# Four window lengths in place of two, and other blocks on the pairs of cores, in a hybrid decoder layer on eight cores

### What is the reference?

```python
xn = rms_norm(h, norm1_w); p = xn @ w_in          # all mixer streams and both gates
y_a = rwkv7_branch(...)   # state[t] = state[t-1]*w + sa*(kk*a) + v*k : needs every earlier token
y_b = mla_branch(...)     # keys and values of every earlier token
h = h + (sigmoid(g_a) * y_a + sigmoid(g_b) * y_b) @ w_out
# PEER: 8 heads x top 16 of 16384 experts, for each token
act = gelu(einsum("td,ted->te", x_blk, peer_u[idx]))
h = h + einsum("te,ted->td", g * act, peer_v[idx])
```

### Which lines change?

The programs become four, with windows of 128, 256, 384 and 512 tokens, chosen by the block's number divided by 2. Cores 0 to 7 hold the blocks 7, 0, 5, 2, 6, 1, 4, 3. Cores 0 and 4 thus run the window of 512, cores 2 and 6 that of 384, cores 3 and 7 that of 256, and cores 1 and 5 that of 128. Places that assumed 4 or 8 chunks are made general. The windows of 128 and 256 are paced.

```diff
--- before.py
+++ after.py
@@ -291,7 +291,7 @@
 
 
     NX, LAG = (len(LEVELS) - 2) * GR, 2
-    GATE_PIECES = (1, 1, 0, 0, 0, 2, 2, 0) if NCH == 8 else (2, 2, 3, 3)
+    GATE_PIECES = {8: (1, 1, 0, 0, 0, 2, 2, 0), 6: (1, 1, 0, 0, 3, 0), 2: (3, 3, 2, 2, 2, 2), 4: (2, 2, 3, 3)}[NCH]
     V_STEPS, V_OUT_STEPS = (12, 15, 17, 19)[:TT], (13, 16, 18, 20)[:TT]
 
     with nc.Block() as block:
@@ -418,7 +418,10 @@
             sp.wait_ge(k_done, PAIRS)
             sp.wait_ge(v_done, TT)
             for f in range(4, KT):
-                sp.wait_ge(sa_done, f - 3)
+                if f - 3 <= NCH:
+                    sp.wait_ge(sa_done, f - 3)
+                else:
+                    sp.wait_ge(s_scored, f - 3)
                 gate_load(f)
             sp.dma_start(k.x_own, io["x_own"]).then_inc(up_ld, 16)
             for j in range(RT):
@@ -875,7 +878,7 @@
             pieces = iter(range(2 * KT))
             for c in range(NCH):
 
-                pe.wait_ge(tf_out, c * RT // GP + 1)
+                pe.wait_ge(tf_out, (c * RT + RT - 1) // GP + 1)
                 if c == 0:
                     pe.wait_ge(x_out, NX + GR)
                 if c:
@@ -901,9 +904,13 @@
                 for _ in range(GATE_PIECES[c]):
                     gate_piece(next(pieces))
             for c in range(NCH, PAIRS + 2):
+                if c < PAIRS:
+                    scores(c)
                 if c - 1 < PAIRS:
                     turn(c - 1)
                 values(c - 2)
+                for _ in range(GATE_PIECES[c] if c < len(GATE_PIECES) else 0):
+                    gate_piece(next(pieces))
             for n in pieces:
                 gate_piece(n)
 
@@ -998,7 +1005,11 @@
                 for t in range(len(QUARTER)):
                     act.activation(table[rope, t * QW:(t + 1) * QW], angle[QUARTER[t]], ACT.Sin)
                 for i in range(1, PAIRS):
-                    last = act.activation(table[QUARTER[i], own], angle[QUARTER[3], QW - C:], ACT.Sin)
+                    if QW < C:
+                        act.activation(table[QUARTER[i], WIN - C:WIN - QW], angle[QUARTER[2]], ACT.Sin)
+                        last = act.activation(table[QUARTER[i], WIN - QW:WIN], angle[QUARTER[3]], ACT.Sin)
+                    else:
+                        last = act.activation(table[QUARTER[i], own], angle[QUARTER[3], QW - C:], ACT.Sin)
                 last.then_inc(rope_ready, 1)
             act.wait_ge(mix_done, 1)
             act.activation(wa[0:64], wa[0:64], ACT.Tanh).then_inc(tw_ready, 1)
@@ -1116,10 +1127,15 @@
                 side_home(Mt[0], g, g + 1)
                 act.wait_ge(KV_done, g + 1)
                 act.activation(by_parity(group(KV, g)), two_banks(6), ACT.Copy).then_inc(KV_out, 1)
-                if g == GR - 1:
-                    act.activation(Vt_last[:, ::2], Vt[g % 2][:, GP - RT::2], ACT.Copy)
-                    act.activation(Vt_last[HALF[0], 1::2], Vt[g % 2][HALF[1], GP - RT + 1::2], ACT.Copy)
-                    act.activation(Vt_last[HALF[1], 1::2], Vt[g % 2][HALF[0], GP - RT + 1::2], ACT.Copy).then_inc(vlast_out, 1)
+                ends = (g + 1) * GP - LAST * RT
+                if ends > 0:
+                    new = min(ends, GP, RT)
+                    src, dst = Vt[g % 2][:, GP - new:], Vt_last[:, ends - new:ends]
+                    act.activation(dst[:, ::2], src[:, ::2], ACT.Copy)
+                    act.activation(dst[HALF[0], 1::2], src[HALF[1], 1::2], ACT.Copy)
+                    last = act.activation(dst[HALF[1], 1::2], src[HALF[0], 1::2], ACT.Copy)
+                    if g == GR - 1:
+                        last.then_inc(vlast_out, 1)
 
 
             def beside_inverse(n):
@@ -1503,8 +1519,10 @@
                     for j in range(RT):
                         last = dve.tensor_scalar(k.g[:, j], k.g[:, j], k.vec("rw_ln_w", j), None, ALU.mult)
                     last.then_inc(tail_dve, 1)
-            for j in range(LAST, PAIRS):
-                bottom(j)
+            for c in range(NCH, PAIRS + 1):
+                bottom(c - 1)
+                if c < PAIRS:
+                    top(c)
 
 
             def tail(ins):
@@ -1618,7 +1636,7 @@
     early = [k.view(kb, [2 * D]) for kb in (0, 8, 56, 64, 72, 80, 98, 138, 154.25, 178.25)]
     rows = early + [k.view(kb, [2 * D]) for kb in (106, 122, 90, 162.25, 114, 146.25, 130, 186.25, 170.25)]
     NROWS = len(rows)
-    paced = k.window < T
+    paced = k.window <= T // 2
     ps = k.ps
     fold = k.const("fold_twice")[:, 0:C]
     iota = k.const("iota").unsqueeze(1).unsqueeze(1)
@@ -1941,7 +1959,12 @@
 
 def chunk_of(core):
 
-    return core // 2 if core % 2 else NCORES // 2 + core // 2
+    return (7, 0, 5, 2, 6, 1, 4, 3)[core]
+
+
+def place_of(chunk):
+
+    return chunk // 2
 
 
 def core_inputs(inputs, core):
@@ -1952,7 +1975,7 @@
     window[:, T - end:] = x[:end].T
     where[:, T - end:] = positions[:, :end]
     x_own = x[end - C:end].reshape(C, 2, T).transpose(1, 0, 2).reshape(P, T)
-    return {"xT": window, "x_own": np.ascontiguousarray(x_own), "positions": where, "mask": core_mask(chunk_of(core)), "late": np.full((1, 1), chunk_of(core) >= NCORES // 2, np.int32)}
+    return {"xT": window, "x_own": np.ascontiguousarray(x_own), "positions": where, "mask": core_mask(chunk_of(core)), "place": np.full((1, 1), place_of(chunk_of(core)), np.int32)}
 
 
 ARENA_KB = 200.25
@@ -2018,12 +2041,20 @@
                     nc.all_engine_barrier()
 
         free = nc.snapshot_sems()
-        late = nc.values_load(io["late"], min_val=0, max_val=1)
-        with nc.If(late == 1):
-            program("late", T)
+        place = nc.values_load(io["place"], min_val=0, max_val=3)
+        with nc.If(place == 3):
+            program("four", 4 * P)
         nc.restore_sems(free)
         with nc.Else():
-            program("early", T // 2)
+            with nc.If(place == 2):
+                program("three", 3 * P)
+            nc.restore_sems(free)
+            with nc.Else():
+                with nc.If(place == 1):
+                    program("two", 2 * P)
+                nc.restore_sems(free)
+                with nc.Else():
+                    program("one", P)
 
 
 PHASES = [phase_trunk, phase_peer]
```

### What did one profiled run look like?

The page is one execution under the profiler, slowest core; times in us unless marked ns, Lnnn a source line. Parts: engine busy times, 40 slices in busy tenths (PEclk is TensorE's granted clock), DMA queues, the critical chain, the costliest instruction groups (busy, mean ns, idle before and its releaser), DMA issues. The chain is left out here.

```text
span 466.6 us, 9309 instructions; the slowest of 8 cores (460.6 to 466.6 us)
## 1 busy us (share of the span) xinstructions
PE 357.4 (77%) x3778; PEld 163.7 (35%) x3778; DVE 301.9 (65%) x664; ACT 149.8 (32%) x331; POOL 120.1 (26%) x135
## 2 busy tenths in 40 slices
PE   7798988988899598989989776408755767677663
PEld 2445433458656465545444342202110111111111
DVE  3588868976864587366551179999965555555452
ACT  4369696344557555412120121211100000000000
POOL 2870000001289100000000017616764433340000
PEclk9999999998999889999999799558997565655657
DMA  6915333311452331078799999999999999999991
GB/s 236 280 47 196 123 104 105 109 44 51 93 166 49 93 93 49 14 169 181 247 324 332 331 323 358 371 406 379 405 390 405 386 408 383 401 376 385 348 345 43
DMA packets 20847, 111.35 MB, mean 239 GB/s; under 512 B 2624, under 2 KB 3008, under 8 KB 10688
## 3 DMA queue, kind: packets, MB, share of 16 engines
q0 software_dynamic: 9504, 67.11, 37.4%
q1 hardware_dynamic: 10880, 43.37, 31.0%
q10 hardware_dynamic: 416, 0.23, 0.2%
HBM read 110.24 MB, written 0.26 MB: 237 GB/s over the span
## 5 line engine op out<-in xcount | busy, mean ns | idle before, releaser
L1710 PE MATMUL ps<-arena 128*64 128x512 f32 x256 | 99.8, 872 | 60.5 <-DVE arena L1841 58.6
L1848 DVE CUSTOM_DVE_ANT_0 arena<-arena 128x1024 f32<-128x1024 f32 x64 | 78.4, 1225 | 53.0 <-DMA arena<-in_peer_uv_dram,arena 52.8
L1875 POOL DMA_INDIRECT arena<-in_peer_uv_dram,arena x62 | 64.4, 1039 | 187.2 <-DVE arena L1797 124.6
L1710 PEld LDWEIGHTS ps<-arena 128*64 128x64 f32 x256 | 18.9, 176 | 142.2 <-issue 142.2
L1750 ACT ACTIVATE arena<-arena 128x1 f32<-128x1 f32 x64 | 13.0, 203 | 134.2 <-DVE arena L1848 129.6
L481 PE MATMUL ps<-arena 128*128 128x65 f16 (+2 forms) x408 | 50.1, 281 | 5.2 <-DVE arena L1218 5.2
L1585 POOL TENSOR_TENSOR arena<-arena,consts 128x512 f32<-128x512 f32 x20 | 25.8, 1328 | 90.9 <-PE ps L530 74.7
L481 PEld LDWEIGHTS ps<-arena 128*128 128x128 f16 (+1 forms) x408 | 25.7, 98 | 32.1 <-issue 7.9
L622 PE MATMUL ps<-arena 64*64 64x64 f32 x1152 | 23.9, 230 | 7.6 <-issue 5.4
L622 PEld LDWEIGHTS ps<-arena 64*64 64x64 f32 x1152 | 20.8, 142 | 20.9 <-issue 14.3
L1218 DVE SCALAR_TENSOR_TENSOR arena<-arena 128x1024 f16<-128x1024 f32 (+1 forms) x18 | 21.4, 1186 | 10.1 <-ACT arena L975 10.0
(11 more groups left out here) (332 smaller groups left out, 542.1 us busy)
## 6 DMA issues: line engine op xcount, KB each, us to landing
arena<-in_w_in_dram SPq DMA_DIRECT2D x18, 512.0 KB, 4.2
arena<-in_w_gate_dram SPq DMA_DIRECT2D x16, 512.0 KB, 5.5
arena<-in_w_q_dram SPq DMA_DIRECT2D x8, 1024.0 KB, 24.5
arena<-in_w_out_dram SPq DMA_DIRECT2D x8, 512.0 KB, 14.4
arena<-in_xT_dram SPq DMA_DIRECT2D x4, 512.0 KB, 5.9
arena<-in_mla_w_o_dram SPq DMA_DIRECT2D x4, 512.0 KB
arena<-in_rw_w_o_dram SPq DMA_DIRECT2D x4, 512.0 KB
arena<-in_peer_uv_dram,arena POOLq DMA_INDIRECT x66, 33.7
```

The lines of the kernel that those rows point to most:

```text
L1710: last = pe.matmul(ps[HALF[b], 5 + b], weights[:, j % 4], rows[s][:, D + b * T:D + (b + 1) * T], start=False, stop=j == PICKS - 1)
L1848: dve.tensor_tensor_reduce(junk, rows[s][:, 0:D], xrep, 1.0, 0.0, ALU.mult, ALU.add, dots[:, j:j + 1]).then_inc(dot_done, 1)
L1875: pool.indirect_dma_start(rows[s], None, io["peer_uv"], bass.IndirectOffsetOnAxis(ap=index[:, j:j + 1], axis=0)).then_inc(row_ld[s], 16)
```

### What were the times without the change?

| | before |
|---|---|
| time, median of 3 runs | 470.18 us (467.56 to 470.99) |
| profiled execution: its own time | 468.93 us |
| profiled execution: span of the slowest core (core 2) | 466.6 us |
| spans of all cores | 460.6 to 466.6 us |
| PE / DVE / ACT / POOL busy, core 2 | 77% / 65% / 32% / 26% |
| gathers, core 2 (queue q0) | 67.11 MB in 9504 packets |
| HBM read, core 2 | 110.24 MB |
| chain that ended last, core 2 | DMA 26%, DVE 9%, PE 4% |

### What happened to the run time?

The kernel now needs 2.0% more time.

The change makes the kernel slower: 480.37 us, median of 4 runs (476.56 to 481.06), against 469.93 us before (4 runs); the ratio is 1.020, with an interval of 1.016 to 1.024. The forecast was 463.0 us, faster. Some executions of any of these kernels fall into a slower state, with one die's cores at a lower granted clock: ratios and mean spans here leave them out (two of ten of the kernel with the 256 and 384 programs exchanged, its profiled one among them, and one of ten of the changed kernel with the pace of the 256 window lifted), medians and ranges of time do not.

The account below looks back on a forecast made before the run. The prediction took expert gathers, not arithmetic, to set a core's end where the change acts; gains of 2, 2 to 3 and 1 to 2 us were summed as 6 to 7, giving 463.0 us, range 454 to 469.

Parts of the forecast that it names:

- the pair of 384 and 256 "should end near 450, off the path": Cores 2, 3, 6, 7: larger core gathers about 30 us sooner, pair ends near 450 us, leaving two possible slowest cores.
- The second half of that step: The 256 core of the 384 and 256 pair: it too should end near 450 us, off the path.
- The first gather of the 128 core near 190 us: Neighbours of the 512 cores: window cut from 256 to 128 brings the first gather from 217 to about 190 us.
- That the two cores of a pair share bandwidth: Cores 0 and 1: assumed to share memory bandwidth, 390 + 248 GB/s late in the kernel, against 416 for core 1 alone.
- That the 512 cores gain 4 to 5 us: Cores 0 and 4, program unchanged: two gains through their neighbours, 2 us at the end and 2 to 3 in weight loads.
- The first term, 2 us: Last 35 us of the 512 core: neighbour's gathers done, so 416 instead of 390 GB/s, 2 us gained.
- The second, 2 to 3 us: 512 core's weight loads, 230 to 277 us: neighbour now paced, 390 instead of 341 GB/s, 2 to 3 us counted.
- The last term, 1 to 2 us: Whole kernel: only two cores instead of four can be slowest, 1 to 2 us off core 2's 466.6.

### Why was the prediction wrong?

**The main cause.** The kernel went from 469.93 to 480.37 us because the 256-token program starts about 9 us later and ends over 3 us more dearly, and its cores (3 and 7) end last. It had been reached over one branch that jumps over a program; in the new chain it lies behind two. DVE's first instruction on core 7 moved from 6.57 to 15.81 us, its first gather from 220.5 to 230.4 us, its last whole gather from 443.0 to 451.4 us, its last store from 461.08 to 470.17 us, its end from 464.1 to 476.5 us: 9.1 us up to the last store, 3.3 us after it. (On core 3 it is 2.1 and 3.7 us in that execution; over the timed runs cores 3 and 7 end 9.1 and 11.3 us later.) With the old blocks and windows put back, and the new chain kept (with the code made general inside the programs), the kernel took 481.69 us; with the 256 and the 384 program exchanged in the chain, and all else as changed, it took 471.04 us, a ratio of 1.0004 to the kernel before. The first shows that the loss comes without the new windows and blocks, the second that it goes when the 256 program is reached over one branch again: the late start is the cause of the kernel's loss, and without it the dearer end alone did not make the kernel slower. The second does not show that the rest is free on each core: with the programs exchanged, cores 3 and 7 still ended 2.9 and 1.5 us later than before, the 256 program being no longer the last in the code. In the kernel's time it is not seen, for that goes by the slowest core of each run: before, all eight cores had mean spans of 463.9 to 466.5 us, and with the programs exchanged only these two were above 465. The Trainium skill says in "Runtime: NRT & Kernel Launch", Instruction fetch mechanics, that a taken branch to code outside the fetched window has to wait for a DMA fetch of the target. The trace agrees in kind: the instruction queue q14 carries 16, 22, 28 and 30 packets on cores 0, 2, 7 and 1 (512, 384, 256 and 128 tokens), SyncE's first load comes at 2.6, 3.1 and 6.8 us on cores 0, 2 and 7, and DVE's first instruction at 2.5, 6.6 and 15.8 us. The count of packets is no measure of the delay, though: in the kernel before the second program had 17 of them and the same start of DVE at 6.6 us. Why DVE's second step, 9 us, is larger than its first, 4 us, stays open. A queue behind data loads is not shown: from 4 to 14 us the DMA engines of core 7 were busy 0 to 44% of each stretch of 2 us. With the 384 program in the same third place (the 256 and the 384 program exchanged), the second step was 5 to 6 us, DVE beginning at 11.9 and 12.0 us.

**The end of a program, which the prediction did not count.** In every profiled execution, from the last store's issue to the end of the span it is 3.0 to 3.2 us in the program that stands last in the code, and 6.3 to 8.7 us in every other. After the store, 4 packets of queue q14 and 1 or 2 of q8 run on cores 3 and 7 of the changed kernel and on core 0 of the kernel before, and none on cores 1, 3 and 7 of the kernel before and 1 and 5 of the changed one, which ran the last program. So a program that is not the last seems to jump over what stands behind it, and to wait for code once more; this is read from the traces, and no run changed it alone. For the 256 program, last before and third now, it is 3.3 us on core 7 and 3.7 us on core 3.

**The step that failed: the pair of 384 and 256 "should end near 450, off the path".** The prediction expected the pair with windows of 384 and 256 tokens to end near 450 us, and counted the place of a program in the code as free. No term of its sum had the time from the launch to a program's first instruction, nor that from the last store to the end, though the timeline of the kernel before showed it: DVE at 2.5 us in the first program, 6.57 in the second. Working out the third program from that difference would have given some 4 us; it measured 9.2. The two cores ended at 473.0 and 476.4 us in the mean, against 463.9 and 465.0 before.

**The second half of that step: a paced core gains little from a neighbour that ends early.** An end near 450 us for both cores of the pair needs the 256 core to go faster than before. But the pace (after its first 19 gathers, a core issues a pair of gathers only when an earlier one has landed) made steps of 7.5 to 8.4 us for each pair while the neighbour gathered, and the step after the neighbour's gathers had ended was still 6.7 us; first to last whole gather took 222.5 us before and 221.0 after. So the late start was not absorbed. With the pace of the 256 window lifted, cores 3 and 7 ended at 440 us in place of 473 and 476, cores 2 and 6 at 458 in place of 446 and 447, and the kernel took 468.14 us, a ratio of 0.995 to the kernel before. In the kernel before the same lift cost 2.5% (481.38 us): there the neighbour with 512 tokens had no slack. The pace was set by window length; it belongs on a core only where its neighbour would otherwise end last.

**The first gather of the 128 core near 190 us: wrong.** It came at 217.9 and 210.4 us (216.9 and 221.4 before). The start took 13 us on core 1 (DVE at 5.87 before, 19.30 after), and the smaller window itself saved less than from 512 to 256, where the prediction had gone on in a straight line: from DVE's first instruction to the first gather it is, in the changed kernel, 268 to 271 us with 512 tokens, 245 to 247 with 384, 211 to 215 with 256, and 194 to 199 with 128. The cuts of 128 tokens gave 23, 33 and 17 us in the mean, and the prediction had counted on 27 for the last (217 to 190).

**That the two cores of a pair share bandwidth: right, and shown.** In the kernel before with the pace lifted, core 0 drew 333 GB/s while its neighbour gathered, and 419 to 422 after the neighbour had ended. The Trainium skill's "HBM Reference", Specifications, says that the two cores of a domain share its bandwidth, with about 358 GB/s for each when both stream and about 425 alone; the trace agrees on the second and is 3 to 8% lower on the first: 329 to 347 each, from 300 to 400 us, with both cores of a pair gathering without a pace.

**That the 512 cores gain 4 to 5 us: right in sign, near in size, but not by its two terms.** Mean spans of cores 0 and 4 went from 466.0 and 466.0 us to 463.9 and 461.1. The first term, 2 us, wanted a neighbour whose last gather lands 35 us before the end; the neighbours' last whole gathers were issued at 440.3 and 434.4 us, against 437.3 and 441.6 before. The second, 2 to 3 us, wanted 390 GB/s in place of 341 in the weight loads; core 0 drew 299 from 220 to 240 us (257 before), but 327 and 338 in the two stretches of 10 us behind it (341 and 346 before). What did move is the first gather, from 277.0 to 270.6 us on core 0 and from 275.6 to 273.0 on core 4, and on the four 512 cores of the kernel before it lies anywhere between 271.4 and 278.7. With the old blocks put back, core 4 too came to 463.2 us. So the size is luck as far as these runs show. The gain has no effect on the time, as cores 3 and 7 end last. The last term, 1 to 2 us for fewer cores that can be the slowest, could not be seen for the same reason. The terms add up to 5 to 7 us, not 6 to 7.

**What stays open.** With the choice made in two steps in place of three (first whether the window is above 256, then which of the two programs), the kernel took 476.52 us, and cores 3 and 7 still ended at 470.9 and 470.7 us in the mean, 6 to 7 us later than before. In the profiled execution they end 5.1 and 5.0 us later than before: the first gather is 3 us late, the last store 1.3 and 1.6 us, and the dearer end adds 3.8 and 3.4 us. A run that puts the 256 program last and still reaches it over few branches would test that end; there is none. And 481.69 us with the old blocks is 1 us more than 480.37: there four cores can be the slowest, in the changed kernel two. That was not separated further.

### What carries over to other kernels?

A choice among unrolled programs has a price that grows with the programs passed over, here 4 us for the first and 5 to 11 more for the second on DVE, and over 3 us at the end of each program but the last in the code. Put the programs of the critical cores early in the chain, and read each core's first instruction, and the time from its last store to its end, before you count a split as free. When you change who shares a memory with whom, go through every throttle that was tuned for the old pair: the same pace that gained 2.5% beside a neighbour without slack cost 2.5% beside one with 27 us of it. And a transfer chain limited by its own pace carries a late start on to its end.

### What did the runs show of the hardware that was not expected?

- Passing over a second program held DVE back by 9 us but SyncE's first load by only 3.8 us, on the same core at the same branch depth. In "Advanced Engine Details and Errata", Control Flow Timing, the Trainium skill puts a compare-and-branch at about 108 ns; the step of 3.8 us on SyncE is some 35 times that, so the price is not the branch instruction.
- With the code in the same order in memory, the same 256 program was reached, with the choice made in two steps, in one jump over two programs with DVE at 8.2 us and SyncE at 5.7 us, and in two jumps, over one program each, with DVE at 15.8 and SyncE at 6.8 us. One jump over one program gave 6.3 and 3.0 us. So two jumps held DVE longer than one jump over the same code; for SyncE one long jump costs nearly as much as two, and why is open.
- The number of jumps is not all. DVE began at 11.6 to 12.0 us after two jumps in two cases (the 128 program with the choice made in two steps, the 384 program behind 512 and 256) and at 15.6 to 17.6 us in a third (the 256 program behind 512 and 384); after three jumps it began at 16.8 to 20.5 us. What makes the difference was not separated.
- Leaving a program has a price too: 3.0 to 3.2 us from the last store's issue to the end of the span for the last program in the code, 6.3 to 8.7 us for all others, in 56 spans without an exception.
- A paced core beside an unpaced one leaves bandwidth unused: 622 and 631 GB/s for the two pairs of 256 and 384 from 380 to 400 us, against 683 and 689 with neither core paced.
